# A decoder layer on eight cores: the layout copies of its convolution shared by two issuing engines

**Profile.** The page is one execution under the profiler, slowest core; times in us unless marked ns, Lnnn a source line. Parts: engine busy times, 40 slices in busy tenths (PEclk is TensorE's granted clock), DMA queues, the critical chain, the costliest instruction groups (busy, mean ns, idle before and its releaser), DMA issues.

```text
span 1539.1 us, 24198 instructions; the slowest of 8 cores (1531.0 to 1539.1 us)
## 1 busy us (share of the span) xinstructions
PE 1227.1 (80%) x7544; PEld 688.5 (45%) x7544; DVE 925.8 (60%) x1590; ACT 655.3 (43%) x1100; POOL 273.4 (18%) x440
## 2 busy tenths in 40 slices
PE   2988888877777434067889978899999999999984
PEld 1545444444343234034445644445555555555553
DVE  2467688675555646234356664766666666666675
ACT  0677777544444417300245543423333333333432
POOL 4222246334540012000100001101001010100011
PEclk9989999899998758588989998999999999999997
DMA  6767732201000074610350000501305050310023
GB/s 99 118 90 103 110 55 39 38 0 24 15 8 1 15 155 113 130 26 4 56 82 1 1 1 3 81 1 27 56 1 83 1 83 1 54 30 1 1 88 132
DMA packets 53115, 74.27 MB, mean 48 GB/s; under 512 B 12928, under 2 KB 43008, under 8 KB 51328
## 3 DMA queue, kind: packets, MB, share of 16 engines
q0 software_dynamic: 32208, 59.94, 23.5%
q1 hardware_dynamic: 20784, 12.79, 3.0%
HBM read 111.60 MB, written 8.39 MB: 78 GB/s over the span
## 4 chain that ended last, share of the span: by engine, by line
PE 54%; DVE 14%; issue 10%; SPq 9%; ACT 8%; POOL 2%; DMA 2%; DVEq 1%; ACTq 0%; POOLq 0%
PE ps L246 47%; SPq L899 6%; SPq L891 3%; PE ps L426 2%; DVE X L639 1%; DVE R L1632 1%; ACT R L1585 1%; DVE R L1635 1%; DVE X L1660 1%; DMA WS<-w_in 1%; PE ps L1147 1%; DVE WS L653 1%; DVE R L1645 1%; ACT X L608 1%; ACT R L1591 1%
## 5 line engine op out<-in xcount | busy, mean ns | idle before, releaser
L246 PE MATMUL ps<-R,WS 128*128 128x410 bf16 (+3 forms) x3424 | 674.3, 349 | 156.4 <-DMA WS<-WS 74.2
L246 PEld LDWEIGHTS ps<-R,WS 128*128 128x128 bf16 x3424 | 334.2, 100 | 458.0 <-issue 219.9
L246 PE MATMUL ps<-WS 128*128 128x410 bf16 (+4 forms) x958 | 183.7, 338 | 11.9 <-DMA WS<-WS 11.8
L1582 ACT ACTIVATE R<-ps 128x410 f32<-128x410 f32 x120 | 61.4, 512 | 296.6 <-PE ps L246 295.3
L1632 DVE SCALAR_TENSOR_TENSOR R<-R,pvs 128x410 f32<-128x410 f32 x120 | 77.4, 645 | 156.4 <-ACT R L1585 156.4
L246 PEld LDWEIGHTS ps<-WS 128*128 128x128 bf16 x958 | 92.9, 98 | 87.3 <-issue 16.4
L1653 DVE TENSOR_TENSOR X<-ps,X 128x410 f32<-128x410 f32 x240 | 129.0, 576 | 3.4 <-PE ps L246 2.3
L246 PE MATMUL ps<-R 128*128 128x512 bf16 (+3 forms) x424 | 105.9, 367 | 9.3 <-DVE R L1422 4.7
L544 ACT ACTIVATE X<-ps,sm 128x512 f32<-128x512 f32 (+2 forms) x68 | 44.8, 659 | 116.8 <-PE ps L488 114.6
L1462 POOL COPY R<-R 128x2 f32<-128x2 f32 x96 | 22.3, 232 | 394.9 <-ACT R L1582 394.9
L1635 DVE SCALAR_TENSOR_TENSOR R<-R,pvs 128x410 f32<-128x410 f32 x120 | 77.5, 646 | 12.5
(11 more groups left out here) (206 smaller groups left out, 1627.1 us busy)
## 6 DMA issues: line engine op xcount, KB each, us to landing
WS<-w_up POOLq DMA_DIRECT2D x24, 512.0 KB, 12.8
R<-xpt POOLq DMA_DIRECT2D x8, 1024.0 KB, 10.7
y<-X SPq DMA_DIRECT2D x8, 820.0 KB, 3.9
WS<-w_down POOLq DMA_DIRECT2D x6, 1024.0 KB, 19.4
WS<-w_in POOLq DMA_DIRECT2D x8, 512.0 KB, 14.6
xsreg<-xpt POOLq DMA_DIRECT2D x4, 1024.0 KB, 10.6
WS<-w_kv POOLq DMA_DIRECT2D x8, 512.0 KB, 14.6
X<-xr POOLq DMA_DIRECT2D x3, 1224.0 KB, 33.0
```

Of the source, the lines that this page charges most:

```text
L246: ins = h.matmul(out, l, r, start=(i == 0), stop=(i == len(pairs) - 1))
L1582: h.activation(out=graw_of(gi, wi, c)[:, 2:2 + WC], in_=PS[n % 2][:, 0:WC], func=AF.Copy).then_inc(gr_done, 1)
```

**Starting point.**

| | before |
|---|---|
| time, median of 3 runs | 1541.57 us (1541.45 to 1545.32) |
| the profiled execution: time, span of its slowest core | 1540.62 us, 1539.1 us |
| TensorE busy | 1227.1 us (80%) |
| VectorE, ScalarE, GpSimd busy | 925.8, 655.3, 273.4 us |
| share of the chain that ended last: PE, DVE, issue, SP's queue | 54%, 14%, 10%, 9% |
| of it, SP's issues of the copies back (L899) and there (L891) | 6%, 3% |
| DMA packets under 512 B | 12928 of 53115 |

**Reference program.**

```python
h = rms_norm(x, mix_norm_g); z = h @ w_in
lru_x, lru_gate, conf_a, conf_b = split(z, 4 x 512)
lru_x = causal_dwconv(lru_x, lru_conv_w, lru_conv_b)            # 4 taps
y_lru = rg_lru(lru_x, ...) * gelu(lru_gate)                     # linear recurrence over positions
c = conf_a * sigmoid(conf_b)
c = causal_dwconv(c, conf_conv_w, conf_conv_b)                  # 31 taps, 512 channels
c = silu(layer_norm(c, conf_ln_g, conf_ln_b))
x = x + concat([y_lru, c]) @ w_out
x = x + cross_attention(rms_norm(x), rms_norm(mem)) @ w_o       # 4 heads, 256 memory tokens
g, u = split(rms_norm(x) @ w_up)                                # 2 x 3072
x = x + (gelu(causal_dwconv(g, ffn_conv_w, ffn_conv_b)) * u) @ w_down
return rms_norm(x, final_norm_g)
```

**Modification.** SP issues the copies of phases 0 to 3 and GpSimd those of phases 4 to 7, in both directions, each with semaphores of its own. The way back is one DMA for the full width (64 of 514 bytes a row, in place of 128 at half width), and silu runs over the full width too, after the normalisation of both halves. GpSimd builds 30 of the 32 matrix sets (19 before). The last four gate projections of the LRU stage move behind the last recurrence gates. On GpSimd the copies there stand ahead of the first loads of x and the output weights, and the copies back behind the query weights and ahead of the last two loads of x.

```diff
                     pe_conv4(h, n - 1)
                 if own:
                     pe_z(h, "a", n, 1024 + j * 128)
-                if j == 1 and t - 1 >= NPT:
+                if j == 1 and NPT <= t - 1 < NT - 1:
                     for q in range(4):
                         pe_z(h, "g", n - 5 + q, 512 + q * 128)
                 for i in KVS.get(n, []):
...
                     pe_factors(h, t + 1)
                 if n == 11:
                     pe_gram(h, None)
+            for q in range(4):
+                pe_z(h, "g", N - 4 + q, 512 + q * 128)
 
         def act_gates(h, n):
             t, j = n // 4, n % 4
...
                 for s in SCN.get(n, []):
                     dve_scan(h, s)
                 for i in TD.get(n, []):
-                    if i == 19:
-                        h.wait_ge(z_mm, ZU_END[14])
+                    if i == 30:
                         h.wait_ge(d_v, 32)
-                    if i == 24:
-                        h.wait_ge(z_mm, ZU_END[15])
-                    if i == 30:
                         h.wait_ge(z_mm, len(ZU))
                     spread(h, i, dve_tw)
                 if j == 2 and NPT <= t + 1 < NT and len(DVE_K(t + 1)) > 0:
...
                 h.tensor_tensor(out=x[:, k, :], in0=x[:, k, :], in1=rsb[t % 2][:, 0:416], op=ALU.mult).then_inc(done, 1)
 
 
-        TP = list(range(19))
-        TD = {62 + i: [19 + i] for i in range(5)}
-        TD.update({67 + i: [24 + i] for i in range(6)})
-        TD[73] = [30, 31]
+        TP = list(range(30))
+        TPS = {54 + i: [2 * i, 2 * i + 1] for i in range(9)}
+        TPS.update({63: [18, 19], 64: [20, 21], 65: [22, 23], 67: [24, 25], 68: [26, 27], 69: [28, 29]})
+        TD = {73: [30, 31]}
 
         def spread(h, i, done):
 
...
 
                         h.wait_ge(scan_done, 48)
                         h.wait_ge(d_v, 32)
-                    for i in TP[2 * (n - 54):2 * (n - 53)]:
+                    for i in TPS.get(n, []):
+                        if i == 19:
+                            h.wait_ge(z_mm, ZU_END[14])
+                        if i == 24:
+                            h.wait_ge(z_mm, ZU_END[15])
                         spread(h, i, pool_tw)
                 if j == 2 and t - 1 >= NPT and t + 2 < NT:
                     load_x(h, t + 2)
...
             h.wait_ge(cin_done, 20)
             h.wait_ge(z_mm, len(ZU))
             for g in range(8):
-                for q in range(8):
-                    h.dma_start(out=cinP[16 * q:16 * q + 16, 4 * g:4 * g + 4, 2:262],
-                                in_=cinS[16 * g:16 * g + 16, :, q, :]).then_inc(d_ci[g // 2], 16)
+                to_phases(h, g, range(4), d_ci)
 
             h.wait_ge(cv_mm, 64)
-            for hf, (o, e) in enumerate(HS):
-                for g in range(8):
-                    h.wait_ge(mixc_done, 32 * hf + 4 * g + 4)
-                    for q in range(8):
-                        h.dma_start(out=mixC[16 * g:16 * g + 16, :, q, o:e],
-                                    in_=mx4(g, o, e - o)[16 * q:16 * q + 16, :, :]).then_inc(d_mc[hf], 16)
+            for g in range(8):
+                h.wait_ge(mixc_done, 4 * g + 4)
+                to_channels(h, g, range(4), d_mc)
+
+        def to_phases(h, g, qs, done):
+            for q in qs:
+                h.dma_start(out=cinP[16 * q:16 * q + 16, 4 * g:4 * g + 4, 2:262],
+                            in_=cinS[16 * g:16 * g + 16, :, q, :]).then_inc(done[g // 2], 16)
+
+        def to_channels(h, g, qs, done):
+            for q in qs:
+                h.dma_start(out=mixC[16 * g:16 * g + 16, :, q, 0:257],
+                            in_=mx4(g)[16 * q:16 * q + 16, :, :]).then_inc(done, 16)
 
         def load_xr(h, c):
             a, b = 8 * WS_[c], 8 * WS_[c + 1]
...
         def pool_mix(h):
             h.wait_ge(z_mm, len(ZU))
             h.memset(cinP[:, :, 0:2], 0.0).then_inc(pad_done, 1)
+            h.wait_ge(cin_done, 20)
+            for g in range(8):
+                to_phases(h, g, range(4, 8), d_cip)
             h.wait_ge(mixl_done, 20)
             h.wait_ge(scan_done, N)
             load_xr(h, 0)
...
             h.wait_ge(st_mm, 16)
             for k in range(8):
                 h.dma_start(out=WQ[k], in_=w_q[k * 128:(k + 1) * 128, :]).then_inc(d_wq, 16)
+            for g in range(8):
+                h.wait_ge(mixc_done, 4 * g + 4)
+                to_channels(h, g, range(4, 8), d_mcp)
             load_xr(h, 3)
             load_xr(h, 4)
             h.wait_ge(xadd1, 40)
...
             o, e = HS[hf]
             if hf == 0:
                 if b % 2 == 0:
-                    h.wait_ge(d_ci[b // 2], 256)
+                    h.wait_ge(d_ci[b // 2], 128)
+                    h.wait_ge(d_cip[b // 2], 128)
                 h.wait_ge(pool_tw, sum(1 for i in TP if i < 4 * b + 4))
                 h.wait_ge(dve_tw, sum(1 for i in range(4 * b + 4) if i not in TP))
             for j in range(4):
...
             if c == 0:
                 h.wait_ge(d_wout, 128)
                 h.wait_ge(mixl_done, 20)
-                h.wait_ge(d_mc[0], 1024)
-            if c == 2:
-                h.wait_ge(d_mc[1], 1024)
+                h.wait_ge(d_mc, 512)
+                h.wait_ge(d_mcp, 512)
             s0, s1 = WS_[c], WS_[c + 1]
             for nb in range(8):
                 u = au_of["w", c, nb]
...
             h.wait_ge(var_done, hf + 1)
             h.activation(out=var_s[hf][:, 0:n], in_=var_s[hf][:, 0:n], func=AF.Sqrt).then_inc(std_done, 1)
 
-        def act_silu(h, hf):
-            o, e = HS[hf]
+        def act_silu(h):
             for i in range(32):
                 if i % 4 == 0:
-                    h.wait_ge(xc2_done, 8 * hf + i // 4 + 1)
-                h.activation(out=mx1(i, o, e - o), in_=cv1(i, o, e - o), func=AF.Silu, scale=P("lng", i),
+                    h.wait_ge(xc2_done, 8 + i // 4 + 1)
+                h.activation(out=mx1(i), in_=cv1(i, 0, 257), func=AF.Silu, scale=P("lng", i),
                              bias=P("lnb", i)).then_inc(mixc_done, 1)
 
         def act_mix(h):
...
             act_std(h, 0)
             for B in range(10, 16):
                 act_sums(h, B)
-            act_silu(h, 0)
             act_std(h, 1)
-            act_silu(h, 1)
+            act_silu(h)
             cast(h, ("a", 0))
             for d in (0, 2, 4, 6):
                 act_q(h, 0, d)
...
             h.wait_ge(c_mm, len(CU))
             h.wait_ge(scan_done, N)
             h.wait_ge(mixl_done, 20)
-            h.wait_ge(dve_tw, 13)
-            h.wait_ge(pool_tw, 19)
+            h.wait_ge(dve_tw, 2)
+            h.wait_ge(pool_tw, 30)
             for B in range(10):
                 dve_evac(h, B)
             dve_stats(h, 0)
```

More of the change, by code:

```diff
@@ L125, in build_nc @@
         cv1 = lambda i, o, n: cvR[:, i, o:o + n] if i < 20 else cvW[:, i - 20, o:o + n]
-        mx4 = lambda b, o, n: cvRb[:, 4 * b:4 * b + 4, 2 * o:2 * o + n] if b < 5 else cvWb[:, 4 * b - 20:4 * b - 16, 2 * o:2 * o + n]
-        mx1 = lambda i, o, n: cvRb[:, i, 2 * o:2 * o + n] if i < 20 else cvWb[:, i - 20, 2 * o:2 * o + n]
+        mx4 = lambda b: cvRb[:, 4 * b:4 * b + 4, 0:257] if b < 5 else cvWb[:, 4 * b - 20:4 * b - 16, 0:257]
+        mx1 = lambda i: cvRb[:, i, 0:257] if i < 20 else cvWb[:, i - 20, 0:257]
         cvb = [rb(53584 + 1040 * i, 520) for i in range(2)]
@@ L223, in build_nc @@
         ev_done, sqb_done, cvb_done, std_done = sem("ev_done"), sem("sqb_done"), sem("cvb_done"), sem("std_done")
-        d_v, d_ci, d_mc = sem("d_v"), [sem("d_ci%d" % i) for i in range(4)], [sem("d_mc%d" % i) for i in range(2)]
+        d_v, d_ci, d_mc = sem("d_v"), [sem("d_ci%d" % i) for i in range(4)], sem("d_mc")
+        d_cip, d_mcp = [sem("d_cip%d" % i) for i in range(4)], sem("d_mcp")
         d_xr67, pad_done = sem("d_xr67"), sem("pad_done")
```

**After the run.** Faster: a run takes 3.0% less time than it did.

The kernel takes 1495.06 us (median; the fastest run 1493.09) where the kernel before takes 1541.51: a ratio of 0.9697, 95% interval 0.966 to 0.9734. The time lies in the forecast range, 19 us above the forecast value. Medians are over all executions of a kernel, of which in most kernels one or two fell into a slower state, while the ratios compare the fast ones alone, so differences are read from the ratios. The profiled execution has a span of 1493.2 us on its slowest core, core 2 (1539.1 before, core 1).

What follows compares the result with a forecast made beforehand. TensorE was taken to wait mostly for two sets of small copies issued by one queue between LRU stage and output projection. Gains of 26 + 42 = 68 us, less a few for contention, gave 1476 us, range 1458 to 1498.

Steps and rivals of the forecast that it cites:

- The way there needs 20 to 25 us of issue: Copies before the convolution: SP and GpSimd each issue half, at 0.6 to 0.8 us a copy, 20 to 25 us.
- The feared way to the other side: Both directions: GpSimd takes 3 us a copy, 96 us for 32; time about 1610 us; slower given 0.03.
- Issue begins 3 us earlier, since VectorE no longer builds matrices: End of LRU stage: matrices move to idle GpSimd, freeing VectorE of about 3 us; issue begins near 523 us.
- The last copy there lands near 549, the convolution ends near 571: Way there: last landing near 549 us, convolution's end near 571 rather than 597, a gain of 26 us.
- Silu starts 14 us after the convolution and lasts 16: After the convolution: silu waits for both halves' normalisation, some 14 us; then 32 activations of 0.5 us last 16.
- The copies back follow in its shade and land 5 us later: Way back: 64 copies overlap silu and land 5 us after it, 35 us after the convolution.
- the loads of x only as something that might come too late: Way back: loads of x for the last two blocks, now behind the copies, still have time enough.
- "a few" us for contention: Deduction from the 68 us sum: a few us for contention between the copies and the weight loads.
- The full width frees 42 us up to the third column block: Output projection: third column block waits for nothing more, starting 59 us after the convolution rather than 101, 42 us gained.
- The stages behind only move forward: Stages after the projection's third column block: they only move forward, with no gain of their own in the sum.

**Why the prediction was right in direction and 19 us too bold.**

The kernel before was bound, around the convolution, by one queue that issued 64 small copies one way (48.7 us) and 128 the other (94 us), mostly at 0.6 us each, with TensorE waiting. That two engines now issue them is the main cause of the gain: with the copies of both directions issued by SP alone, and the rest of the change kept, the kernel took 1515.0 us and not 1495.1, by the ratios 22 us of the 46. The same run was still 25 us faster than the kernel before. The changed end of the LRU stage accounts for 6 or 7 of that (1502.4 us with that part alone undone). Of the rest, some 18 us, the trace of that run puts 9 to 10 between the normalisation and the third column block and 2 to 4 behind it (the slowest core and the median of the cores), and these I put down to 64 copies back in place of 128 on one queue; that was not run alone. Another 3 to 6 lie on the way there, where SP issued the same 64 copies; their cause stays open.

The Trainium skill, page "DMA: Bandwidth & Descriptors", section "Issuing engines are not separate DMA queues", says that DMAs started by different engines interleave on the same 16 DMA engines, and that starting them on several saves only issue time, "which is usually small relative to the DMA itself". The first half agrees with the trace, in which SP's copies of 0.60 us became 1.4 to 2.0 when GpSimd began its loads. The second does not fit copies of 32 KB: on SP alone the 64 issues back took 47 us, and the last copy landed 2.1 us after its issue.

Point by point:

- *The way there needs 20 to 25 us of issue.* Right: 25.1 us on SP and 16.3 on GpSimd. The feared way to the other side, 3 us for a copy issued by GpSimd, did not come: 0.51 us.
- *Issue begins 3 us earlier, since VectorE no longer builds matrices.* Too small: 7.3 us. The forecast counted four matrix sets of 0.82 us in the chain and nothing for TensorE. Its last 16 matmuls before the copies took 5.67 us in the kernel before, after 9 us of standing still and at a granted clock of 0.50 to 0.59; after the change, which puts the last gate projections behind the last recurrence gates, they took 2.99 at 1.00.
- *The last copy there lands near 549, the convolution ends near 571.* 554.2 and 573.9. The missed part is that the copy that landed last was under way for 10.8 us: GpSimd is done with its copies 8 us before SP and starts 4.2 MB of loads, and SP's copies of 0.60 us become 1.4 to 2.0. With these loads held until the copies had landed, the last landing came 2.4 us after SP's last issue and not 8 to 10, and the kernel took 1485.2 us, 10 us less by the ratios, whose intervals overlap.
- *Silu starts 14 us after the convolution and lasts 16.* Right: 15.4 and 15.9 us.
- *The copies back follow in its shade and land 5 us later.* This is the step that failed. The copy that landed last was issued 7 us after silu's end and landed 19.9 us after that, 58 us after the convolution and not 35. The forecast had the loads of x only as something that might come too late, and struck "a few" us for contention; it was their traffic that cost. With the third load of x, the query weights and the last two loads of x held until the copies had landed, the projection began 3.7 us after SP's last issue and the kernel took 1480.6 us, 11 us less by the ratios. Holding only the last two loads gave 1491.3 us, which is not told apart from 1495.1; but on every core the projection then began 4.4 to 8.5 us after SP's last issue and not 10.6 to 19.6, so these two loads made up most of the delay.
- *The full width frees 42 us up to the third column block.* 16.5 us. Besides the loads, the choice itself costs: with 128 copies of half the width, shared by both engines, the projection can begin with the first half, and the kernel took 1487.1 us, 7 us less by the ratios, whose intervals overlap. Fewer copies seem to pay while one queue issues; with two, and the loads beside them, they no longer did. Half the width with the loads held was not run.
- *The stages behind only move forward.* They also became 6 us shorter. About 3 of these are the third column block: in the kernel before it began after TensorE had stood still for 17 us, with a granted clock of 0.59 on average from 680 to 700 us (mostly the lower level, 1.2 GHz) and 1.52 us for its first four matmuls; after, it follows the second block at 0.87 us. The other 3 were not looked into.

The sum was too large since each term took the issue away and kept everything else as it was. What was gained beyond the forecast at the start (4 us) and at the end (6) made up for part of the 25 us missing on the way back and the 7 on the way there.

**What to carry to other kernels.**

Where many small DMAs stand between two stages, look first whether a queue's issue time sets the end; a second issuing engine halves that, even GpSimd. Then ask what else that engine issues in the same microseconds: a load put behind the copies in its own queue still holds up copies of either queue that have not landed, so hold bulk loads until the copies have landed where their data is needed late. And ask again whether coalescing still pays once the issue is no longer the limit: here a wider copy made its producer wait for all its input.

**What the runs showed of the hardware.**

On the way back, two queues of small copies take far more of the DMA engines' share than one. In the kernel whose loads wait for the copies back, no load is under way between 588 and 612 us; the stretches (engines' busy time, then granted clock, DMA share, GB/s):

```profile
600.00:604.00 4.00, 0.00 (x0) 0.00 (x0) 0.00 (x0) 3.70 (x8) 4.00 (x9) 0.50 1.35 94
604.00:608.00 4.00, 0.00 (x0) 0.00 (x0) 0.00 (x0) 0.00 (x0) 3.27 (x7) 0.50 1.31 106
```

in the kernel with the same copies issued by SP alone:

```profile
636.00:640.00 4.00, 0.00 (x0) 0.00 (x0) 0.00 (x0) 0.00 (x0) 0.00 (x0) 0.50 0.24 49
```

and on the way there, with two queues, in the kernel whose first loads wait:

```profile
524.00:528.00 4.00, 0.01 (x1) 0.04 (x2) 3.34 (x5) 0.00 (x0) 4.00 (x9) 0.50 0.72 118
```

On the way back twice the data rate takes more than five times the share. On the way there it does not: SP alone had 0.25 to 0.28 at 46 to 56 GB/s there. That the packets of the two queues wait for each other on the way back is one reading of a share above 1; neither this nor why only the way back shows it was tried. Yet SP issued its copies back without a stall, at 0.64 to 0.70 us a copy, and the projection began 3.7 us after its last issue.

In the changed kernel one core of each neighbouring pair ended later than the other, and each time it was the one that began its copies there later: 1.9 us behind gave 11.0 us at the end on cores 0 and 1, 2.0 gave 15.8 on 2 and 3, 3.2 gave 8.4 on 4 and 5, 2.9 gave 5.4 on 6 and 7. The median core gained 52 us, the slowest 46. That the loads of the core ahead slow the copies of the one behind would fit; no run tried it.
